# One running softplus sum, split high and low, for a stick-breaking attention

## The edit

The running sum now includes the chunk's own softplus. It is made first, for every chunk, in one of two `sums` buffers; GpSimd and VectorE split that sum, not the chunk's softplus, into `s_hi` and `s_lo` (four buffers each). TensorE multiplies the chunk's own split sum by the triangle, and the split sum of the chunk before by the rest of the square (`neg_rest`, zero where the triangle is -1), all in fp32r. ScalarE's absolute value waits for a split one chunk older than before. The first columns of a widening chunk, which have no later block, are made by an instruction that adds the bias and multiplies by one. The decode part takes its square product as two products too.

```diff
@@ GpSimd
+            pool.wait_ge(consts, NCONST + 3)
+            nc.gpsimd.affine_select(out=neg_rest[:, :], in_=neg_rest[:, :], compare_op=ALU.is_ge, fill=0.0,
+                                    base=-1, pattern=[[1, P]], channel_multiplier=-1).then_inc(consts, 1)
...
-                    pool.wait_ge(spn_ready, p * NCK + (c + 1))
+                    pool.wait_ge(sums_made, p * NSUMS + sums_upto[c + 1])
                     pool.wait_ge(cum_ready, p * NCK + (c + 1))
                     pool.sem_inc(hi_begun, 1)
-                    nc.gpsimd.tensor_scalar(sp_hi[c % 3][:, 0:W], zl[c % 4][:, 0:W], bias_p[:, hh:hh + 1], 1.0,
-                                            ALU.add, ALU.mult).then_inc(hi_ready, 1)
+                    nc.gpsimd.tensor_scalar(s_hi[c % 4][:, 0:W], sums[c % 2][:, 0:W], 1.0, 0.0,
+                                            ALU.mult, ALU.add).then_inc(hi_ready, 1)
@@ ScalarE
-                    act.wait_ge(sp_ready, p * NCK + (c + 1))
+                    if c >= 4:
+                        act.wait_ge(sp_ready, p * NCK + c)
@@ VectorE
-                    if not last:
-                        dve.wait_ge(spn_ready, p * NCK + (c + 1))
-                        dve.wait_ge(cum_ready, p * NCK + (c + 1))
-                    if top:
-                        V.tensor_scalar(later[c % 4][:, 0:W], t, bias_p[:, hh:hh + 1], None, ALU.add
-                                        ).then_inc(later_ready, 1)
-                        nl += 1
-                    elif not last:
-                        Wb = CHUNKS[c - 1][3]
-                        dve.wait_ge(later_ready, p * NLATER + nl)
-                        V.scalar_tensor_tensor(later[c % 4][:, W - Wb:W], t[:, W - Wb:W], bias_p[:, hh:hh + 1],
-                                               later[(c - 1) % 4][:, 0:Wb], ALU.add, ALU.add
-                                               ).then_inc(later_ready, 1)
-                        if Wb < W:
-                            V.tensor_scalar(later[c % 4][:, 0:W - Wb], t[:, 0:W - Wb], bias_p[:, hh:hh + 1], None,
-                                            ALU.add).then_inc(later_ready, 1)
-                            nl += 1
-                        nl += 1
+                    dve.wait_ge(spn_ready, p * NCK + (c + 1))
+                    total = sums[c % 2]
+                    Wb = 0 if top else CHUNKS[c - 1][3]
+                    if Wb:
+                        dve.wait_ge(sums_made, p * NSUMS + sums_upto[c])
+                        V.scalar_tensor_tensor(total[:, W - Wb:W], t[:, W - Wb:W], bias_p[:, hh:hh + 1],
+                                               sums[(c - 1) % 2][:, 0:Wb], ALU.add, ALU.add).then_inc(sums_made, 1)
+                    if Wb < W:
+                        V.scalar_tensor_tensor(total[:, 0:W - Wb], t[:, 0:W - Wb], bias_p[:, hh:hh + 1],
+                                               ones[:, 0:W - Wb], ALU.add, ALU.mult).then_inc(sums_made, 1)
+                    dve.wait_ge(cum_ready, p * NCK + (c + 1))
                     dve.wait_ge(hi_ready, p * NCK + (c + 1))
-                    V.scalar_tensor_tensor(sp_lo[c % 3][:, 0:W], t, bias_p[:, hh:hh + 1],
-                                                sp_hi[c % 3][:, 0:W].bitcast(F32), ALU.add, ALU.subtract
-                                                ).then_inc(sp_ready, 1)
+                    V.tensor_tensor(s_lo[c % 4][:, 0:W], total[:, 0:W], s_hi[c % 4][:, 0:W].bitcast(F32),
+                                    ALU.subtract).then_inc(sp_ready, 1)
@@ TensorE
-                    M(z, neg_tri[:, :], sp_lo[c % 3][:, 0:W], start=False, stop=False, skip_group_check=True)
-                    t = M(z, neg_tri[:, :], sp_hi[c % 3][:, 0:W], start=False, stop=top, skip_group_check=True)
+                    M(z, neg_tri[:, :], s_lo[c % 4][:, 0:W], start=False, stop=False, skip_group_check=True)
+                    t = M(z, neg_tri[:, :], s_hi[c % 4][:, 0:W], start=False, stop=top, skip_group_check=True)
                     if not top:
                         Wb = CHUNKS[c - 1][3]
-                        pe.wait_ge(later_ready, p * NLATER + later_upto[c])
-                        t = M(z[:, W - Wb:W], neg_ones[:, :], later[(c - 1) % 4][:, 0:Wb], start=False, stop=True,
+                        M(z[:, W - Wb:W], neg_rest[:, :], s_lo[(c - 1) % 4][:, 0:Wb], start=False, stop=False,
+                          skip_group_check=True)
+                        t = M(z[:, W - Wb:W], neg_rest[:, :], s_hi[(c - 1) % 4][:, 0:Wb], start=False, stop=True,
                               skip_group_check=True)
                     t.then_inc(cum_ready, 1)
```

More of the change, by code:

```diff
@@ L112, in build @@
     NCK = len(CHUNKS)
[L114 to L118, removed]
+    sums_upto = [0]
+    for n, (_, _, _, W, top, _) in enumerate(CHUNKS):
+        sums_upto.append(sums_upto[-1] + 1 + (not top and W > CHUNKS[n - 1][3]))
+    NSUMS = sums_upto[NCK]
     SEGMENT_ENDS = [n for n, chunk in enumerate(CHUNKS) if chunk[5]]
@@ L144, in build @@
         ones = sb("ones", [P, P])
-        neg_ones = sb("neg_ones", [P, P])
         neg_tri = sb("neg_tri", [P, P], F32R)
+        neg_rest = sb("neg_rest", [P, P], F32R)
         ident_b = sb("ident_b", [P, P], BF16)
@@ L220, in build @@
         zl = [sb(f"zl{i}", [P, HALF], F32, s_att) for i in range(4)]
-        sp_hi = [sb(f"sp_hi{i}", [P, HALF], F32R, s_att) for i in range(3)]
-        sp_lo = [sb(f"sp_lo{i}", [P, HALF], F32R, s_att) for i in range(3)]
-        later = [sb(f"later{i}", [P, HALF], F32, s_att) for i in range(4)]
+        sums = [sb(f"sums{i}", [P, HALF], F32, s_att) for i in range(2)]
+        s_hi = [sb(f"s_hi{i}", [P, HALF], F32R, s_att) for i in range(4)]
+        s_lo = [sb(f"s_lo{i}", [P, HALF], F32R, s_att) for i in range(4)]
         att = [sb(f"att{i}", [P, HALF], F32, s_att) for i in range(2)]
@@ L320, in build @@
             ktok_ps, ktok_made, vtok_ps, vtok_made, small_ps, small_made, tok_out, z_ready,
-            abs_made, e_made, l_ready, q_pads, spn_ready, hi_ready, sp_ready, later_ready, cum_ready,
+            abs_made, e_made, l_ready, q_pads, spn_ready, hi_ready, sp_ready, sums_made, cum_ready,
             att_ready, pv_done, yc_hi_made, yc_made, pad_zero, own_mask, own_made, dec_o_ps, xg_ps,
@@ L336, in build @@
             "small_ps", "small_made", "tok_out", "z_ready", "abs_made", "e_made", "l_ready", "q_pads",
-            "spn_ready", "hi_ready", "sp_ready", "later_ready", "cum_ready", "att_ready", "pv_done",
+            "spn_ready", "hi_ready", "sp_ready", "sums_made", "cum_ready", "att_ready", "pv_done",
             "yc_hi_made", "yc_made", "pad_zero", "own_mask", "own_made", "dec_o_ps", "xg_ps",
@@ L556, in _ @@
             nc.gpsimd.memset(ones[:, :], 1.0).then_inc(consts, 1)
-            nc.gpsimd.memset(neg_ones[:, :], -1.0).then_inc(consts, 1)
+            nc.gpsimd.memset(neg_rest[:, :].bitcast(F32), -1.0).then_inc(consts, 1)
             nc.gpsimd.memset(mask_b[:, :], NEG).then_inc(consts, 1)
@@ L564, in _ @@
                                     base=0, pattern=[[-1, P]], channel_multiplier=1).then_inc(consts, 1)
-            nc.gpsimd.affine_select(out=neg_tri[:, :], in_=neg_ones[:, :], compare_op=ALU.is_ge, fill=0.0,
+            nc.gpsimd.affine_select(out=neg_tri[:, :], in_=neg_rest[:, :], compare_op=ALU.is_ge, fill=0.0,
                                     base=0, pattern=[[-1, P]], channel_multiplier=1).then_inc(consts, 1)
@@ L570, in _ @@
                                     base=0, pattern=[[-1, P]], channel_multiplier=1).then_inc(consts, 1)
-            pool.wait_ge(consts, NCONST + 1)
+            pool.wait_ge(consts, NCONST + 3)
+            nc.gpsimd.affine_select(out=neg_rest[:, :], in_=neg_rest[:, :], compare_op=ALU.is_ge, fill=0.0,
+                                    base=-1, pattern=[[1, P]], channel_multiplier=-1).then_inc(consts, 1)
             nc.gpsimd.tensor_copy(ident_b[:, :], ident[:, :]).then_inc(consts, 1)
@@ L655, in _ @@
             act.dma_start(g_pre[:, :], norm_mix_pre[0, :].partition_broadcast(P)).then_inc(gpre_in, 16)
-            act.wait_ge(consts, NCONST + 4)
+            act.wait_ge(consts, NCONST + 5)
             for b in range(len(IN_BATCHES) + 1):
@@ L1067, in _ @@
                 dve.wait_ge(biasp_made, p * 2 + 2)
-                nl = 0
                 def segment_lo(n):
@@ L1119, in _ @@
+                    dve.wait_ge(cum_ready, p * NCK + (c + 1))
                     dve.wait_ge(hi_ready, p * NCK + (c + 1))
-                    V.scalar_tensor_tensor(sp_lo[c % 3][:, 0:W], t, bias_p[:, hh:hh + 1],
-                                                sp_hi[c % 3][:, 0:W].bitcast(F32), ALU.add, ALU.subtract
-                                                ).then_inc(sp_ready, 1)
-                assert nl == NLATER
+                    V.tensor_tensor(s_lo[c % 4][:, 0:W], total[:, 0:W], s_hi[c % 4][:, 0:W].bitcast(F32),
+                                    ALU.subtract).then_inc(sp_ready, 1)
@@ L1170, in _ @@
```

(10 more changed lines are left out.)

## The computation

```python
def stick_breaking(q, k, v, bias, qpos):
    kpos = jnp.arange(k.shape[1])
    z = (jnp.einsum('bqhd,bkhd->bhqk', q, k).astype(jnp.float32) * SB_SCALE
         + bias.astype(jnp.float32)[None, :, None, None])
    mask = kpos[None, :] < qpos[:, None]
    log_rest = jnp.where(mask, jax.nn.log_sigmoid(-z), 0.0)
    after = lax.cumsum(log_rest, axis=3, reverse=True) - log_rest
    a = jnp.where(mask, jnp.exp(jax.nn.log_sigmoid(z) + after), 0.0)
    return jnp.einsum('bhqk,bkhd->bqhd', a.astype(v.dtype), v)
```

## Baseline

| what | before |
|---|---|
| time, median of 3 | 1932.49 us (1931.7 to 1933.04) |
| profiled execution: its time, its span | 1931.59 us, 1929.9 us |
| TensorE busy | 1873.4 us (97%) |
| VectorE, ScalarE, GpSimd busy | 832.3 us (43%), 542.7 us (28%), 294.2 us (15%) |
| the second head pair, 158 to 250 us: TensorE, VectorE, ScalarE, GpSimd busy | 88.34, 54.81, 55.38, 23.48 us |
| in that pair, VectorE's `zl` waited for ScalarE | 5.2 us in 3 waits, one of 1.94 us inside the loop |
| granted TensorE clock in that pair | 1.00 |

### One profiled run, no edit

The page is one execution under the profiler, slowest core; times in us unless marked ns, Lnnn a source line. Parts: engine busy times, 40 slices in busy tenths (PEclk is TensorE's granted clock), DMA queues, the critical chain, the costliest instruction groups (busy, mean ns, idle before and its releaser), DMA issues.

```text
span 1929.9 us, 28935 instructions
## 1 busy us (share of the span) xinstructions
PE 1873.4 (97%) x11137; PEld 1751.9 (91%) x11137; DVE 832.3 (43%) x1064; ACT 542.7 (28%) x871; POOL 294.2 (15%) x319
## 2 busy tenths in 40 slices
PE   6999999999999999999999989999999999999997
PEld 6778786968869989999999969999999999999996
DVE  5565747375612222223224286443124442344436
ACT  5464647372110010000002453222012220123213
POOL 1121213132401101101110121001000101001012
PEclk9999999999799999999999999999999999999998
DMA  5202020304231111111114122111111111111302
GB/s 161 67 23 65 18 70 0 87 0 127 81 98 49 44 39 49 43 49 44 44 49 143 34 88 70 51 43 44 45 53 43 43 43 44 55 43 43 135 29 93
DMA packets 162139, 113.45 MB, mean 59 GB/s; under 512 B 5374, under 2 KB 152198, under 8 KB 161805
## 3 DMA queue, kind: packets, MB, share of 16 engines
q1 hardware_dynamic: 160893, 108.08, 18.7%
q10 hardware_dynamic: 1200, 4.75, 0.7%
HBM read 95.60 MB, written 13.40 MB: 56 GB/s over the span
## 4 chain that ended last, share of the span: by engine, by line
PE 84%; DVE 8%; issue 3%; ACT 2%; POOL 2%; DMA 1%; SPq 0%; DVEq 0%; POOLq 0%; ACTq 0%
PE ps L1415 64%; PE ps L1425 10%; DVE zl L1098 2%; PE misc L1506 2%; POOL sp_hi L590 2%; PE misc L1401 1%; PE ps L1680 1%; PE ps L1496 1%; PE misc L1588 1%; PE misc L1587 1%; DVE later L1115 1%; DVE later L1111 1%; DVE sp_lo L1120 1%; PE ps L1491 1%; DVE hn L1272 0%
## 5 line engine op out<-in xcount | busy, mean ns | idle before, releaser
L1020 DVE TENSOR_TENSOR w_lo<-stage,w_hi 128x1024 fp32r<-128x1024 f32 x148 | 184.6, 1247 | 591.4 <-POOL w_hi L546 591.1
L1415 PE MATMUL ps<-h_hi,w_lo 128*128 128x344 f32 x1896 | 404.4, 322 | 0.7 <-DVE y_lo L1211 0.7
L1415 PE MATMUL ps<-h_lo,w_hi 128*128 128x344 f32 x1896 | 403.1, 321 | 0.0
L1415 PE MATMUL ps<-h_hi,w_hi 128*128 128x344 f32 x1896 | 401.0, 320 | 0.0
L546 POOL TENSOR_SCALAR w_hi<-stage 128x1024 fp32r<-128x1024 f32 x148 | 157.5, 1064 | 1291.8 <-PE ps L1415 1103.9
L1415 PEld LDWEIGHTS ps<-h_hi,w_lo 128*128 128x128 f32 x1896 | 319.6, 188 | 2.7 <-issue 1.4
L1415 PEld LDWEIGHTS ps<-h_lo,w_hi 128*128 128x128 f32 x1896 | 321.4, 189 | 0.0
L1415 PEld LDWEIGHTS ps<-h_hi,w_hi 128*128 128x128 f32 x1896 | 316.4, 188 | 0.0
L1425 PE MATMUL ps<-h_hi,w_lo 128*128 128x344 f32 x408 | 150.7, 369 | 0.0
L943 ACT ACTIVATE up<-ps 128x1032 f32<-128x1032 f32 x44 | 45.5, 1034 | 354.7 <-PE ps L1415 353.0
L1425 PE MATMUL ps<-h_hi,w_hi 128*128 128x344 f32 x408 | 137.0, 336 | 0.0
(11 more groups left out here) (258 smaller groups left out, 2586.9 us busy)
## 6 DMA issues: line engine op xcount, KB each, us to landing
stage<-in_w_in SPq DMA_DIRECT2D x48, 512.0 KB, 3.9
stage<-in_w_up SPq DMA_DIRECT2D x44, 512.0 KB, 3.8
stage<-in_w_down SPq DMA_DIRECT2D x16, 448.0 KB, 3.3
stage<-in_w_branch SPq DMA_DIRECT2D x24, 256.0 KB, 2.7
x_scratch<-trunk SPq DMA_DIRECT2D x1, 4128.0 KB, 12.5
x_back<-x_scratch SPq DMA_DIRECT2D x1, 4128.0 KB, 14.4
x_tok<-in_x_prompt SPq DMA_DIRECT2D x8, 512.0 KB, 8.2
kv_pg<-in_cache_k SPq DMA_DIRECT2D x16, 256.0 KB, 3.6
```

The source lines that it names most:

```text
L1020: V.tensor_tensor(w_lo[par][:, :, :], stage[par][:, :, :], w_hi[par][:, :, :].bitcast(F32), ALU.subtract).then_inc(w_lo_made, 1)
L1415: last = M(ps[par][:, c, :], w[par][:, k, :], x[:, c * CH:(c + 1) * CH], start=(k == 0 and s == 0), stop=(k == n - 1 and s == 2))
```

## A guess before measuring

The prediction took VectorE's loop with GpSimd as the longer one, TensorE's saving turning into waits. It added 6.5 us a pair, 26 for four, to 1932.5, near 1958 us, and predicted 1957 us, range 1937 to 1974.

## Measured

Change in run time: +1.6%.

The kernel after takes 1964.41 us (median of four runs, 1962.87 to 1966.27) against 1932.10 us before: a ratio of 1.0165, 95% interval 1.0151 to 1.0179, or 32 us more. The profiled execution has a span of 1963.0 us, 33.1 more than before; TensorE is busy 1860.4 us, 13 less.

A forecast was written before the change was run, and what follows sets the result against it.

The forecast's parts named there:

- The lap: VectorE's loop with GpSimd in the attention: a 512-column chunk takes about 3.2 us instead of 2.88, 0.34 more.
- The sum over a pair: VectorE's loop, 24 chunks: 13 us added, some 11.5 before TensorE's tail, 1 given back, so 10.5 a pair.
- the simpler subtraction: VectorE's low part in the attention: two inputs rather than three give back 1 us a pair.
- The slack: VectorE's two waits of about 1.9 us a pair, together 3.9, were to absorb part of the added work.
- my 6.5: Attention loops: net growth of 6.5 us a pair, after VectorE's slack is taken off its added time.
- my 26: Four attention pairs: 6.5 us each, 26 us slower in all.
- TensorE's saving: Attention square product: two fp32r products replace one fp32, saving 22 us over four pairs, all turned into waits.
- The other side: Attention loops: VectorE runs ahead through narrow chunks, TensorE stays the limit, 22 us come off to 1911; chance faster 0.12.

## Afterwards

### Why the prediction was right

The kernel got slower by 32 us; I had forecast 25 (1957 us, range 1937 to 1974). **The main cause is the order of the work between VectorE and GpSimd.** The new kernel splits the running sum, so GpSimd's rounding can only begin once VectorE has made that sum, and VectorE then waits for GpSimd before it can take the low part. Holding back the rounding in the old kernel until its running sum was made, with every operation as before, cost 30.5 of the 32 us (1962.55 us against 1932.08).

- **The lap.** I had said that a 512-column chunk would cost VectorE's loop about 3.2 us where it had taken 2.88. The trace shows 3.22: 0.87 for softplus, 1.02 to GpSimd's start, 0.72 to the low part, 0.61 to the next softplus, with VectorE idle for 0.99. That it fits to 0.01 us is in part luck: the hand-offs to GpSimd and back took 0.27 and 0.10 us where I had put 0.2 and 0.03, and GpSimd's and VectorE's own parts 0.62 and 0.61 where I had put 0.69 and 0.67.
- **The sum over a pair.** I had put VectorE's addition at 10.5 us a pair. Between the first softplus of the second pair and the third pooling copy, VectorE's time less its two waits went from 50.9 to 62.0 us: 11.1. I had let the simpler subtraction give back 1 us a pair beyond a lap of 3.2; the measured lap of 3.22 has it in already, since the longer hand-offs used it up.
- **The slack: the mis-sized term.** I had let all of VectorE's 3.9 us of slack a pair absorb the addition. Those waits went from 1.94 and 1.93 us to 0.57 and 0.26, so 3.0 were absorbed. The loop grew by 11.1 less 3.0, or 8.1 us, for my 6.5; the tail of the pair gave 0.4 back, and the measured period grew by 7.7 us, or 31 over four pairs for my 26.
- **TensorE's saving.** I had worked out 22 us of TensorE time from the faster products and said that it would all turn into waits. The time per product is as forecast: 0.46 us where the fp32 one took 0.86 for 512 columns, and TensorE waited 44 us more for the low part. It is not quite all: the faster products alone, in the old order, made the kernel 5 to 6 us faster (1926.03 us), and putting a slow fp32 product back into the new kernel made it 4 to 6 us slower (1970.00 us).
- **The other side.** I had given 12 in 100 to TensorE staying the limit and the kernel coming down to 1911 us, with VectorE running ahead. VectorE did not get ahead. In the second pair of the old kernel the chain of waits already ran round VectorE and GpSimd for some 38 of the loop's 55 us, and through TensorE for nearly all the rest, where a plain 512-column step took it 3.13 to 3.24 us against VectorE's 2.88. In the new kernel TensorE has some 6 of 63 us of that chain: its plain step is no longer the longer one beside VectorE's 3.22.
- **The rest of the account.** From the first pair to the fourth a period took 101.9 us in the old kernel, 109.5 with the order alone changed and 109.6 in the new one, so what else the change did nearly cancelled. On one side, the last chunk of each half, which made no sum before, has a lap of 3.22 us (3.35 where it also widens) against 2.37 with the order alone. Less the simpler subtraction, 0.08 us in each of six plain wide chunks, that is 2.1 us more of VectorE's time in the loop of a pair. On the other side, VectorE's two waits fell from 0.96 and 1.41 us to 0.57 and 0.26, which took in 1.5 of it, and the tail of the pair gave back most of the rest. The faster products are part of the fall in the waits: with the slow one put back, they were 0.96 and 0.65. What made up the other half, and whether the looser wait of the absolute value has a share in it, was not isolated.

The wait for GpSimd can be removed, but not for free. With the low part taken one chunk later the kernel became slower still (1974.52 us), since the low part then stood behind scores made in the same TensorE step, a ring of 6.31 us. With ScalarE's logarithm moved ahead of the absolute value in addition, it took 1947.20 us, 14 us less than with the logarithm moved alone (1960.75 us): the 512-column step fell to 2.69 us. That gain agrees with the wait's cost from the other side. It is less than the full amount, and three other waits of VectorE have grown over the attention: 31.3 us for TensorE before a copy (1.1 in the new kernel), 19.1 for GpSimd before a weight split (0.2), and 39.7 for ScalarE's logarithm (10.7 with the logarithm moved alone). That these take the remainder was read from the trace and not tested.

### What to carry to other kernels

When a value is split between engines, look at what each half waits for, and not only at what each operation costs: feeding the split from a later result put two hand-offs in series, 0.34 us a chunk and more, and cost 30 us without one additional operation. A saving on an engine that is 97% busy over the whole kernel can be worth only a quarter of its size in a stage where another engine's lap is on the path for most of the time (5 of 22 us here); follow the chain of waits through one period to see how much of it the engine holds. And do not count idle times as slack in full: of 3.9 us here, 3.0 were used up. A hand-off hidden by running one chunk later uses up distance in the pipeline; before doing it, follow the ring that the later result closes.

### What the runs showed of the hardware

VectorE and GpSimd slow each other down, depending on the operation. GpSimd's rounding of 512 columns took 1.21 us when VectorE's running sum (two inputs in SBUF) had started 0.11 us ahead of it, and 0.69 us when VectorE stood idle; in the kernel after, without a per-partition bias as input, it took 0.62. The other way round, VectorE's 128-column tensor-scalar took 0.51 to 0.72 us while GpSimd was rounding and 0.28 us with GpSimd idle, in the old kernel with the order changed. The Trainium skill, SBUF — State Buffer, section "SBUF: two separate sides", says that the two engines share a pair of ports as an exclusive lock, held for the whole instruction by whichever starts first, and that it comes into play when VectorE runs in a two-port mode, or has two SBUF inputs while GpSimd reads SBUF. The trace agrees: 0.64 us of blocking, the remainder of VectorE's sum, and some 0.57 of its own work make GpSimd's 1.21, if a little less than the 0.69 it takes alone. So the old order hid less of GpSimd's work than it seemed to: from the sum's start to the low part's it took 1.35 us, with the two engines side by side, and one after the other they take 1.74. That is why a plain chunk lost only 0.34 us rather than all of GpSimd's 0.72.

A native fp32 product of 512 columns took 0.86 us in two records, and an fp32r one 0.23, a ratio of 3.7. The Trainium skill, FP8 and Floating Point Precision, section "TensorE Precision Notes", gives four passes for true fp32; the rows come close to it.

In the loop of the kernel after TensorE was busy about three quarters of the time (48.15 of the 62.9 us from 184.5 to 247.4 us) and its granted clock stayed at 1.00, which is 2.4 GHz; the waiting did not bring the clock down there.
